# Out projections of four mixers: earlier splits of their weight units, a gelu in halves, and exchanged weight halves

## What was changed

In the first block, the first two out units are split before the second gated sum on VectorE, and their high parts before the turned y on ScalarE. In the second block, the last two input units come in the other order (contraction half 4 to 7 first, then 0 to 3), so that the inputs 4 to 7 can be overwritten after the first of them. The out units come contraction half by contraction half, the attention's half first for both output halves. The third out unit's low part is made before the turned attention output. The gelu's table is asked for ahead of it, and its product, copy and subtraction go in two halves.

```diff
-        stage(("in_2", l), w["mix_in_2"][l], 0, 10)
-        stage(("out_2", l), w["mix_out_2"][l], 0, 4)
+        stage(("in_2", l), w["mix_in_2"][l], 0, 8)
+        for i in (9, 8):
+            stage(("in_2", l), w["mix_in_2"][l], i, 1)
+        for i in (0, 2, 1, 3):
+            stage(("out_2", l), w["mix_out_2"][l], i, 1)
...
-        def feature_unit(pair, n, u):
+        def feature_unit(pair, n, u, kt0):
...
-            yield from feature_unit((6, 7), n + 8, 0)
+            yield from feature_unit((6, 7), n + 8, 0, 4)
...
-            yield from feature_unit((6, 7), n + 9, 1)
+            yield from feature_unit((6, 7), n + 9, 1, 0)
...
-                    half, u = divmod(i, 2)
+                    u, half = divmod(i, 2)
...
-                    elif (tile, i) == (0, 1):
-                        pe.wait_ge(*(yield rec_v, ("xt", l)))
+                    elif (tile, i) == (0, 2):
+                        pe.wait_ge(*(yield rec_v, ("xt", l, 1)))
...
# mixer_1_act
-            split_hi(first["branch", l] + 4)
+            split_hi(first["out", l] + 2)
...
# second_block_act
             split_hi(n + 14)
+            act.wait_ge(unit_used, n + 10)
+            for tile in range(TILES):
+                yield from turned_hi(mod_a, (mod_p, ("turned_o", l, tile)), BT, tile, tile, ("hi_o", l, tile))
+            act.activation(root_of_one[:, :], ident[:, 0:1], ACT.Gelu_apprx_tanh)
             act.wait_ge(unit_used, n + 11)
-            for tile in range(TILES):
-                yield from turned_hi(mod_a, (mod_p, ("turned_o", l, tile)), BT, tile, tile, ("hi_o", l, tile))
...
-            act.wait_ge(*(yield rec_v, ("gated", l)))
-            act.activation(xt_hi[:, 0:BT, :], u_rg[:, :, :], ACT.Copy).then_inc(*rec_a.did(("xt", l)))
+            for i in range(2):
+                act.wait_ge(*(yield rec_v, ("gated", l, i)))
+                act.activation(xt_hi[:, 2 * i:2 * i + 2, :], u_rg[:, 2 * i:2 * i + 2, :], ACT.Copy).then_inc(
+                    *rec_a.did(("xt", l, i)))
...
# mixer_1_dve
             yield from gated_sum(l, 0)
+            split_lo(first["out", l] + 2)
...
# second_block_dve
-            split_lo(n + 13)
+            split_lo(n + 14)
...
-            dve.wait_ge(*(yield rec_a, ("gelu", l, 1)))
-            dve.tensor_tensor(flat(u_rg), flat(u_rg), flat(spare_rg), ALU.mult).then_inc(*rec_v.did(("gated", l)))
-            dve.wait_ge(*(yield rec_a, ("xt", l)))
-            dve.tensor_tensor(xt_lo[:, 0:BT, :], u_rg[:, :, :], xt_hi[:, 0:BT, :].bitcast(F32), ALU.subtract).then_inc(
-                *rec_v.did(("xt", l)))
+            pairs = [slice(2 * i, 2 * i + 2) for i in range(2)]
+            for i, pair in enumerate(pairs):
+                dve.wait_ge(*(yield rec_a, ("gelu", l, i)))
+                dve.tensor_tensor(u_rg[:, pair, :], u_rg[:, pair, :], spare_rg[:, pair, :], ALU.mult).then_inc(
+                    *rec_v.did(("gated", l, i)))
+            for i, pair in enumerate(pairs):
+                dve.wait_ge(*(yield rec_a, ("xt", l, i)))
+                dve.tensor_tensor(xt_lo[:, pair, :], u_rg[:, pair, :], xt_hi[:, pair, :].bitcast(F32), ALU.subtract).then_inc(
+                    *rec_v.did(("xt", l, i)))
...
-                yield from add_gated(tile, (0, 6)[tile], lambda half: given((unit_used, n + 13 + 2 * half)) if tile else
+                yield from add_gated(tile, (0, 6)[tile], lambda half: given((unit_used, n + 14 + half)) if tile else
```

More of the change, by code:

```diff
@@ L716, in feature_unit @@
                 for k in range(4):
-                    last = product(dst, hi[:, k, cut], lo[:, k, cut], xt_hi[:, 4 * u + k, :], xt_lo[:, 4 * u + k, :],
+                    last = product(dst, hi[:, k, cut], lo[:, k, cut], xt_hi[:, kt0 + k, :], xt_lo[:, kt0 + k, :],
                                    u == 0 and k == 0 and m % 2 == 0, u == 1 and k == 3, skip=True)
@@ L798, in second_block_pe @@
             n = first["in_2", l]
-            yield from feature_unit((4, 5), n, 0)
+            yield from feature_unit((4, 5), n, 0, 0)
             yield from gla_decay_pe(l)
-            yield from feature_unit((4, 5), n + 1, 1)
+            yield from feature_unit((4, 5), n + 1, 1, 4)
             taken[4], taken[5] = (rec_v, ("u", l, 1)), (rec_v, ("u", l, 3))
-            yield from feature_unit((6, 7), n + 2, 0)
-            yield from feature_unit((6, 7), n + 3, 1)
+            yield from feature_unit((6, 7), n + 2, 0, 0)
+            yield from feature_unit((6, 7), n + 3, 1, 4)
             taken[6], taken[7] = (at_a, ("q", l)), (at_a, ("k", l))
@@ L1291, in second_block_act @@
             split_hi(n + 14)
-            act.wait_ge(unit_used, n + 11)
+            act.wait_ge(unit_used, n + 10)
             for tile in range(TILES):
                 yield from turned_hi(mod_a, (mod_p, ("turned_o", l, tile)), BT, tile, tile, ("hi_o", l, tile))
+            act.activation(root_of_one[:, :], ident[:, 0:1], ACT.Gelu_apprx_tanh)
+            act.wait_ge(unit_used, n + 11)
             act.wait_ge(*(yield rec_v, ("square", l)))
```

## What the kernel has to compute

```python
# first block, each layer, between two feed-forwards
y = jax.nn.sigmoid(za) * (o @ w_branch_a) + jax.nn.sigmoid(zb) * y_b   # y_b = (u * mixed) @ w_branch_b
m = y @ w_out
x = layer_norm(ALPHA * x + m, ln_g[l, 1], ln_b[l, 1])

# second block, each layer, before the feed-forward (layer 0) or the experts (layer 1)
rg_out = rg_lru(u, wa, ba, wx, bx, lam) * jax.nn.gelu(rg_gate)
gla_out = gla_branch(q, k, v, g, f_low, wg2, bg, gla_g)
mix = jnp.concatenate([rg_out, gla_out], axis=-1) @ w_out
x = x + gt_m * mix
```

## Where the time went without the edit

| | before |
|---|---|
| time, median of 3 runs | 2488.38 us (2487.51 to 2491.3) |
| profiled execution: time, span | 2481.77 us, 2480.5 us |
| TensorE matmul busy (PE) | 2344.2 us, 95% |
| VectorE busy (DVE) | 1885.7 us, 76% |
| ScalarE busy (ACT) | 1411.9 us, 57% |
| one `w_lo` subtraction on VectorE, mean of 515 | 2293 ns |
| one `w_hi` copy on ScalarE, mean of 515 | 1912 ns |
| chain that ended last | PE 67%, DVE 20%, ACT 6%, DMA 4% |
| mean granted TensorE clock | 0.98 |

### Profiler output for the unedited kernel

How to read it: one execution, slowest core, us unless ns; L and a number is a source line. 1 busy time by engine, 2 the same in 40 slices (tenths; PEclk the granted TensorE clock), 3 DMA queues, 4 the chain that set the end, 5 groups by cost and what they waited for, 6 DMA issues and landing times.

```text
span 2480.5 us, 27606 instructions
## 1 busy us (share of the span) xinstructions
PE 2344.2 (95%) x11240; PEld 1943.9 (78%) x11240; DVE 1885.7 (76%) x1903; ACT 1411.9 (57%) x1423; POOL 95.2 (4%) x114
## 2 busy tenths in 40 slices
PE   7999999999999999999899998889999999999997
PEld 6888787887888887887777877768777787787875
DVE  6767757667667766666765457679999999999997
ACT  5445644444444663444554445557777777777775
POOL 0000400000000310000100001000000000000000
PEclk9999999999999999999899998989999999999999
DMA  9665446766674443875436545359989999898994
GB/s 370 263 237 187 136 136 255 286 245 223 268 270 167 168 170 110 321 299 186 162 128 216 190 162 171 118 194 346 330 324 343 327 350 336 323 342 330 345 338 186
DMA packets 84770, 611.50 MB, mean 247 GB/s; under 512 B 9569, under 2 KB 9761, under 8 KB 14865
## 3 DMA queue, kind: packets, MB, share of 16 engines
q1 hardware_dynamic: 79488, 591.50, 64.8%
q0 software_dynamic: 5136, 17.92, 2.3%
HBM read 608.29 MB, written 1.10 MB: 246 GB/s over the span
## 4 chain that ended last, share of the span: by engine, by line
PE 67%; DVE 20%; ACT 6%; DMA 4%; issue 2%; POOL 0%; SPq 0%; DVEq 0%; ACTq 0%; POOLq 0%
PE bank L424 21%; PE bank L426 21%; PE bank L425 21%; DVE w_lo L1404 9%; DMA raw<-in_moe_up 4%; ACT w_hi L1025 3%; PE bank L455 1%; PE bank L566 1%; PE bank L909 1%; DVE hidden L1998 1%; DVE xt_lo L1477 1%; DVE out_lo L1974 1%; DVE ht_lo L2007 1%; PE bank L882 1%; PE bank L884 1%
## 5 line engine op out<-in xcount | busy, mean ns | idle before, releaser
L1404 DVE TENSOR_TENSOR w_lo<-raw,w_hi 128x2048 fp32r<-128x2048 f32 x515 | 1177.2, 2293 | 300.2 <-ACT w_hi L1025 296.7
L1025 ACT ACTIVATE w_hi<-raw 128x2048 fp32r<-128x2048 f32 x515 | 982.1, 1912 | 258.8 <-PE bank L426 221.3
L424 PE MATMUL bank<-w_hi,xt_hi 128*128 128x512 f32 x1744 | 697.7, 400 | 27.9 <-DVE w_lo L1404 14.9
L426 PE MATMUL bank<-w_hi,xt_lo 128*128 128x512 f32 x1744 | 684.6, 393 | 0.0
L425 PE MATMUL bank<-w_lo,xt_hi 128*128 128x512 f32 x1744 | 684.3, 392 | 0.0
L424 PEld LDWEIGHTS bank<-w_hi,xt_hi 128*128 128x128 f32 x1744 | 330.9, 190 | 96.9 <-issue 22.4
L426 PEld LDWEIGHTS bank<-w_hi,xt_lo 128*128 128x128 f32 x1744 | 330.2, 189 | 71.3
L425 PEld LDWEIGHTS bank<-w_lo,xt_hi 128*128 128x128 f32 x1744 | 331.2, 190 | 64.8
L424 PE MATMUL bank<-w_hi,ht_hi 128*128 128x512 f32 x792 | 310.3, 392 | 13.2 <-DVE ht_lo L1432 7.8
L426 PE MATMUL bank<-w_hi,ht_lo 128*128 128x512 f32 x792 | 308.8, 390 | 0.0
L425 PE MATMUL bank<-w_lo,ht_hi 128*128 128x512 f32 x792 | 308.3, 389 | 0.0
(11 more groups left out here) (329 smaller groups left out, 2250.4 us busy)
## 6 DMA issues: line engine op xcount, KB each, us to landing
raw<-in_moe_up SPq DMA_DIRECT2D x176, 1024.0 KB, 6.8
raw<-in_ffn_up SPq DMA_DIRECT2D x88, 1024.0 KB, 8.6
raw<-in_moe_down SPq DMA_DIRECT2D x88, 1024.0 KB, 7.0
raw<-in_mix_in SPq DMA_DIRECT2D x60, 1024.0 KB, 5.0
ada_w<-in_ada SPq DMA_DIRECT2D x32, 1536.0 KB, 6.5
raw<-in_ffn_down SPq DMA_DIRECT2D x44, 1024.0 KB, 6.5
raw<-in_dense_up SPq DMA_DIRECT2D x22, 1024.0 KB, 5.0
raw<-in_mix_out SPq DMA_DIRECT2D x16, 1024.0 KB, 5.1
```

Of the source, the lines that this page charges most:

```text
L424: pe.matmul(dst, hi_l, hi_r, start=start, stop=False, skip_group_check=skip)
L426: return pe.matmul(dst, lo_l, hi_r, start=False, stop=stop, skip_group_check=skip)
L1025: act.activation(hi_unit(n), raw_unit(n), ACT.Copy).then_inc(hi_made, 1)
L1404: dve.tensor_tensor(lo_unit(n), raw_unit(n), hi_unit(n).bitcast(F32), ALU.subtract).then_inc(lo_made, 1)
```

## A guess before measuring

The prediction took TensorE, 95% busy where the change acts, to bound the kernel. Removing 18 us of waits and about 5 us of lower clock was to give 2465 us, range 2459 to 2475.

## Timing with the edit

Run time went down by 1.1%.

The changed kernel takes 2459.33 us (median of 4 runs, 2455.51 to 2470.35) against 2487.95 us for the kernel before beside it. The ratio is 0.9894, 95% interval 0.9878 to 0.991: about 26 us faster, 22 to 30 by the interval (the two medians lie 28.6 us apart). The profiled execution fell from a span of 2480.5 us to 2454.1 us.

A forecast was written before the change was run, and what follows sets the result against it.

The forecast's parts named there:

- The first block's wait goes whole, 9.6 us: First block's mixer ends: TensorE's 4.78 us wait per layer for the first out unit's low part goes, 2 x 4.78 us.
- the way to end slower, at about 2494 us: First block, VectorE: early subtractions (about 4.5 us) delay the turned y, halved operations add fixed costs; chance of slower 0.02.
- The second block's two waits go, 8.6 us: Second block's mixer ends: waits of 1.50 us (attention output's low half) and 2.78 us (recurrent half) go, 2 x 4.28 us.
- About 5 us of clock: Behind the waits in both blocks: most of 8 us lost to a lower TensorE clock comes back, summed as about 5.
- The three places: Lower clock after the waits: 1.5 and 3.5 us by mean grants over 50 us, perhaps 3 in second block's layer 1.
- A later wait could draw the clock down instead: TensorE after the removed waits: a later wait might lower the clock, against the expected return of most of 8 us.

## Looking back

### Why the prediction was right, and where its terms were off

The main cause stands: six TensorE waits for an operand that was made too late, one at each end of the first block's mixers and two at each end of the second block's, are gone, 18.1 us in all, and with them the half clock (1.2 GHz instead of 2.4) that followed some of them. Between two TensorE transposes that mark each of the four mixer ends, the time (the way, for short) fell from 102.98 us to 76.15 us in sum, 26.83 us less, against 26.4 us of the whole span. With the first block's early splits alone the kernel was 15 us faster (ratio 0.994), with the second block's part alone 11 us (0.9957), and each part alone gave its own block's ends the times that they have in the changed kernel.

- *The first block's wait goes whole, 9.6 us.* Right. 2 x 4.78 us went; the early subtractions ended 1.8 us ahead of TensorE's need, where about 2 had been counted. They do push back the low half of the turned y, by 0.43 us in the trace where 0.3 had been counted, and TensorE has other products in that time, so the way to end slower, at about 2494 us, did not come about.
- *The second block's two waits go, 8.6 us.* Right in size. What removes them is in part another thing than forecast. The exchange of the weight halves, which lets the attention output be converted under the last input unit, takes the 1.50 us: with the conversion put back behind that unit, each layer took 1.73 us longer. It also frees ScalarE for the table load and so starts the gelu 2.4 us earlier, 0.2 us behind the last input unit instead of 2.6. The new order of the products (both output halves' attention products first) adds 1.0 us: with the old order a wait of 0.76 us returned, not 2.78. Working by halves and asking early for the gelu's table brought nothing on top of that: without them the way was 26.30 us, the same as with them. This doesn't make the halves worthless: they shorten the chain from 4.9 to 3.5 us, and the order covers 5.46 us of it, so either nearly does without the other. With both left out the estimate is a wait of about 2.2 us; no run shows it.
- *About 5 us of clock.* Undersized. The three places had been priced at 1.5, 3.5 and 3 us, 8 together, and then taken at 5 without a row for the discount. Against the same ways without half clock, the kernel before had lost 1.61 and 2.83 us in the first block and 2.87 us in layer 1 of the second, 7.3 us. What is left, 1.4 us, goes to the restarts behind the waits (first matmuls of 0.47 to 0.50 us where others take 0.39), which the sum had put at nothing. So 18.1 + 1.4 + 7.3 = 26.8 us, where 18 + 5 had been forecast. That the idle time draws the clock down is shown by filling it: with 36 matmuls in the 4.78 us the products behind it ran at 0.39 us each instead of 0.63, in both layers, with the weights as late as ever. The granted clock is 1.00 at all four ends of the changed kernel; the matmuls of 512 columns start 0.23 us apart at 2.4 GHz and 0.43 us apart at 1.2 GHz.

  The Trainium skill, "TensorE: Matmul & The Clock Gate", section "What's actually happening", says that "the default state is throttled, and activity releases the throttle"; the filled wait agrees, 0.39 us against 0.63.
- *A later wait could draw the clock down instead.* Not at the four ends. Elsewhere the changed kernel still has half clock: seven matmuls of 0.63 us from 1614.67 us on, behind a wait of 2.11 us among the experts.
- *Part of the clock's share is not the change's to claim.* The 4.78 us wait was followed by half clock in all four places where it was traced unfilled, for 6 matmuls of 0.63 us in one and 11 or 12 in the others. The waits of 1.50 and 2.78 us in the second block were followed by it in two of the six places where they were traced: layer 1 of the kernel before (2.87 us), and layer 0 where the first block's wait had been filled (1.61 us). With the first block's part alone neither layer lost anything. So the 2.87 us belong to that execution of the kernel before; what decides between the two was not tried.

The result, 2459.33 us, lies 0.33 us inside the range (2459 to 2475), low mostly because the clock and the restarts were undersized. That it fell just inside is luck: the four runs went from 2455.51 to 2470.35 us. The ratio, put on the 2488.38 us that the forecast started from, gives 2462 us.

### What to carry to other kernels

Where one engine prepares operands for the bottleneck, look at the row that ends the bottleneck's wait and ask what stood ahead of its producer in program order; moving ready work into that producer's own idle time cost nothing here that TensorE saw. Price such a wait with what follows it: here 18.1 us of waits cost 26.8. When several fixes are put on one wait, take them back one at a time: one of them here (the halves) was not needed. But taking back one alone shows little where two stand in for each other, as the halves and the order of the products do here; for such a pair both must go in one run.

### What the runs showed of the hardware that was not expected

The table load of ScalarE ran ahead of the wait of the activation that needs it: with the gelu's early request and its halves left out, the load stood at 1250.99 us, straight behind the conversion of the attention output, while the gelu itself started at 1255.25 when TensorE had finished. So a request for the table by hand gained nothing here, where the conversion ended well before the gelu's operands were there. In every group of its rows the load takes 1.28 us on average. Before the change:

```profile
1267.97 1.09 ACT L1078 ACTIVATE xt_hi<-bank 128x512 fp32r<-128x512 f32 x2 [5.24 <-PE bank L426]
1269.07 1.28 ACT L1297 ACT_TABLE_LOAD   x1
1270.37 1.09 ACT L1297 ACTIVATE spare_rg<-bank 128x512 f32<-128x512 f32 x2
```

The Trainium skill, "ScalarE: Activation LUTs", section "What ACT_TABLE_LOAD costs", gives 1283 ns for it, which agrees, and a drain of about 1380 ns beside it, which these rows do not show: the gelu started at 1270.37 us, 1.30 us after its load at 1269.07, and the load straight behind the conversion.

The last stage is where the executions differ most. From the turned x of the last mixer to the end, the eight traces took 876.4 us (before), 877.4 (after) and 878.6 to 885.0 us (the six variants), though no edit lies there. The cause stays open. ScalarE's wait for the experts' weights does not account for it: it was 33.8 us where the stage took 884.8 us (the kernel before with its first wait filled) against 23.3 us in the trace of before, but 16.1 us, the least of all, where the stage took 882.6 us (the changed kernel with the old order of the products). That is why ways between marks, not totals of one run, decide the small questions here.
